# Program's first and last microseconds: input order, deferred squares, interleaved first panels, and another order of the last norm and stores

**Profile.** One profiled execution on the slowest core, in us unless ns is written; L12 is line 12 of the kernel. 1 busy time (PEld: TensorE's weight loads), 2 busy tenths in 40 slices (PEclk: granted clock), 3 DMA queues, 4 the chain that ended last, 5 costly groups with the idle time before them and its releaser, 6 DMA issues.

```text
span 2407.8 us, 35580 instructions
## 1 busy us (share of the span) xinstructions
PE 2361.4 (98%) x11542; PEld 1867.9 (78%) x11542; DVE 1115.3 (46%) x1852; ACT 880.9 (37%) x1369; POOL 1189.5 (49%) x1568
## 2 busy tenths in 40 slices
PE   8999999999999999999999999999999999999997
PEld 6776777677888888877778888888877678888885
DVE  5457755443323224536664344354346555242434
ACT  4354444454322224324333222245334243222254
POOL 5345553335555455643335646466533246555564
PEclk9999999999999999999999999999999999999998
DMA  4221112124232222321213323223321222323222
GB/s 157 88 88 49 49 45 71 53 67 130 96 105 98 85 96 96 102 91 65 97 48 102 105 88 105 87 83 109 103 74 53 88 80 96 105 89 104 88 95 88
DMA packets 62837, 211.61 MB, mean 88 GB/s; under 512 B 7008, under 2 KB 7392, under 8 KB 62736
## 3 DMA queue, kind: packets, MB, share of 16 engines
q1 hardware_dynamic: 57168, 196.21, 24.4%
q10 hardware_dynamic: 5568, 14.04, 1.7%
HBM read 208.06 MB, written 2.16 MB: 87 GB/s over the span
## 4 chain that ended last, share of the span: by engine, by line
issue 46%; POOL 39%; PE 10%; POOLq 2%; DVE 1%; ACT 1%; DMA 0%; DVEq 0%; ACTq 0%; SPq 0%
POOL w_lo L1851 38%; PE acc L278 3%; PE acc L280 3%; PE acc L279 3%; POOLq L1884 2%; PE sc L423 0%; PE pt L354 0%; PE po L372 0%; DMA x<-in_x 0%; POOL qcur L1881 0%; POOL kcur L1881 0%; POOLq L1857 0%; POOLq L1848 0%; DVE x_queries L1440 0%; DVE act_lo L1226 0%
## 5 line engine op out<-in xcount | busy, mean ns | idle before, releaser
L1851 POOL TENSOR_TENSOR w_lo<-raw,w_hi 128x256 fp32r<-128x256 f32 x1502 | 1141.9, 792 | 1189.6 <-ACT w_hi L740 1188.1
L278 PE MATMUL acc<-act_hi,w_hi 128*128 128x512 f32 x1768 | 706.6, 400 | 15.1 <-DVE act_lo L1226 10.9
L280 PE MATMUL acc<-act_hi,w_lo 128*128 128x512 f32 x1768 | 690.8, 391 | 0.0
L279 PE MATMUL acc<-act_lo,w_hi 128*128 128x512 f32 x1768 | 690.1, 390 | 0.0
L740 ACT CAST w_hi<-raw 128x1024 fp32r<-128x1024 f32 (+1 forms) x390 | 392.4, 1017 | 369.3 <-PE acc L280 214.9
L278 PE MATMUL acc<-y_hi,w_hi 128*128 128x512 f32 x1108 | 442.0, 399 | 1.0 <-POOL w_lo L1851 1.0
L280 PE MATMUL acc<-y_hi,w_lo 128*128 128x512 f32 x1108 | 433.3, 391 | 0.0
L279 PE MATMUL acc<-y_lo,w_hi 128*128 128x512 f32 x1108 | 432.8, 391 | 0.0
L278 PEld LDWEIGHTS acc<-act_hi,w_hi 128*128 128x128 f32 x1768 | 333.2, 188 | 92.5 <-issue 15.0
L280 PEld LDWEIGHTS acc<-act_hi,w_lo 128*128 128x128 f32 x1768 | 332.7, 188 | 71.3
L279 PEld LDWEIGHTS acc<-act_lo,w_hi 128*128 128x128 f32 x1768 | 333.3, 188 | 66.8 <-issue 1.9
(11 more groups left out here) (312 smaller groups left out, 2120.3 us busy)
## 6 DMA issues: line engine op xcount, KB each, us to landing
raw<-in_w_ffn_wide SPq DMA_DIRECT2D x120, 512.0 KB, 3.2
raw<-in_w_in SPq DMA_DIRECT2D x104, 512.0 KB, 3.2
raw<-in_w_rest SPq DMA_DIRECT2D x72, 512.0 KB, 3.2
raw<-in_w_gate SPq DMA_DIRECT2D x24, 512.0 KB, 3.2
raw<-in_w_ple_gate SPq DMA_DIRECT2D x16, 512.0 KB, 3.2
raw<-in_w_branch SPq DMA_DIRECT2D x24, 256.0 KB, 2.7
raw<-in_w_ffn_narrow SPq DMA_DIRECT2D x16, 384.0 KB, 3.0
x<-in_x ACTq DMA_DIRECT2D x12, 256.0 KB, 2.8
```

The source lines that it names most:

```text
L278: nc.tensor.matmul(dst, w[0], src[0], start=start, stop=False)
L279: nc.tensor.matmul(dst, w[0], src[1], start=False, stop=False)
L280: return nc.tensor.matmul(dst, w[1], src[0], start=False, stop=stop)
L1851: last = nc.gpsimd.tensor_tensor(w_lo[:, slot, cut], raw[:, slot % 2, cut], w_hi[:, slot, cut], ALU.subtract)
```

**Timings so far.**

| | before |
|---|---|
| median of 3 runs | 2404.3 us (2404.0 to 2408.57) |
| profiled execution, its own time | 2409.64 us |
| its span in the profile | 2407.8 us |
| granted TensorE clock, mean | 0.992 |
| busy: PE / PEld / DVE / ACT / POOL | 2361.4 (98%) / 1867.9 / 1115.3 / 880.9 / 1189.5 us |
| chain that ended last | issue 46%, POOL 39%, PE 10% |
| first TensorE product starts | 8.79 us |
| last product of the last gate panel starts | 2386.87 us |

**Reference program.**

```python
def first_block(x, ...):
    h = rmsnorm(x, norm_mix_g[l])
    proj = h @ w_in[l]                     # the program's first panels
    ...

def second_block(x, p, ...):
    for i in range(DEPTH_2):
        ...
        gate = jax.nn.sigmoid(rms_norm(h, ple_norm_w[i]) @ w_ple_gate[i])
        h = h + gate * (p[i] @ w_ple_proj[i])
    return rms_norm(h, final_norm_w)       # the program's last tiles

def rms_norm(x, w):
    xf = x.astype(jnp.float32)
    y = xf * lax.rsqrt(jnp.mean(xf * xf, axis=-1, keepdims=True) + NORM_EPS)
    return (y * w.astype(jnp.float32)).astype(x.dtype)
```

**Change tried.** At the start x tile 0 is loaded ahead of the parameters, and x tile 2 ahead of the second panel's weights; tiles 0 and 1 come through ScalarE's queue, the others through SyncE's. Squares and their sums run three tiles behind the high and low parts. VectorE makes the first panel's low weights in parts of 512 columns. TensorE takes tiles 0 to 4 of panel 0, then tiles 0 to 4 of panel 1, then tiles 5 to 7 for both in turn. At the end the last gate panel is evacuated ahead of the products of tile 6; squares run one tile behind the sigmoids; TensorE sums the squares of tiles 5, 6 and 7 itself; tiles 6 and 7 aren't scaled by the gain beforehand but in the final pass; VectorE scales tiles 2 to 7 and GpSimd tiles 0 and 1; and the stores go through the queues of SyncE and ScalarE, four each. The load and split of two panels behind the last one, which nothing used, is gone.

```diff
--- before.py
+++ after.py
@@ -142,6 +142,7 @@
     ret_out = [po, pt]
     mid_rstd, mid_square = kcur[:, 0, :], kcur[:, 1, :]
     last_rstd = pt[:, :]
+    last_squares = [probs_t[:, 1, :], probs_t[:, 0, :], probs[:, 1, :]]
     mid_squares = [tab[:, 0, :], tab[:, 1, :]]
     latent_bank = [acc[:, 0, :], sc[:, 1, :]]
     b_stat = [qcur[:, 0, :], qcur[:, 1, :], kcur[:, 0, :], kcur[:, 1, :]]
@@ -215,10 +216,14 @@
         @blk.sync
         def _(sp):
 
-            for j in range(2):
-                sp.dma_start(raw[:, j, :], dram["w_in1"][j]).then_inc(raw_loaded[j], 16)
-            for k in range(4, KD):
+            def load_x(k):
                 sp.dma_start(x[:, k, :], dram["x"][:, k, :]).then_inc(x_loaded[k], 16)
+
+            sp.dma_start(raw[:, 0, :], dram["w_in1"][0]).then_inc(raw_loaded[0], 16)
+            load_x(2)
+            sp.dma_start(raw[:, 1, :], dram["w_in1"][1]).then_inc(raw_loaded[1], 16)
+            for k in range(3, KD):
+                load_x(k)
             sp.dma_start(consts[:, :, :], dram["consts"]).then_inc(S("const_loaded"), 16)
             sp.dma_start(masks[:, :, :], dram["masks"]).then_inc(S("const_loaded"), 16)
             sp.dma_start(positions[:, :], dram["positions"].partition_broadcast(P)).then_inc(S("pos_loaded"), 16)
@@ -265,8 +270,10 @@
                     n = load(src, l * PER_LAYER, n, src.shape[0])
                 assert n == N_BLOCK1 + PER_LAYER
 
-            load(dram["w_in1"][0:LOOK], 0, N_PANELS, LOOK)
-            sp.wait_ge(lo_done, N_PANELS + LOOK + 2)
+            sp.wait_ge(lo_done, N_PANELS + 2)
+            for ready, i, k in (("out_ready", 1, 2), ("out_ready", 3, 4), ("out_ready_too", 1, 0), ("out_ready", 5, 6)):
+                sp.wait_ge(S(ready), i)
+                sp.dma_start(out[k * P:(k + 1) * P, :], wb[:, k, :]).then_inc(S("out_stored"), 16)
 
 
         @blk.tensor
@@ -475,7 +482,26 @@
                 nc.tensor.matmul(bank[p], c["head_mean"], src, start=True, stop=True).then_inc(S(done), 1)
 
 
-            normed_gemm(0, N_A, 12, 0)
+            def first_panel(j, k):
+                return tile_products(acc[:, j, :], j, 0, P, KD, act_in, part=range(k, k + 1))
+
+            pe.wait_ge(S("first_lo"), 1)
+            for k in range(5):
+                if k == 4:
+                    pe.wait_ge(lo_done, 3)
+                pe.wait_ge(S("norm_split"), k + 1)
+                first_panel(0, k)
+            pe.wait_ge(lo_done, 4)
+            for k in range(5):
+                first_panel(1, k)
+            for k in range(5, KD):
+                pe.wait_ge(S("norm_split"), k + 1)
+                for j in range(2):
+                    last = first_panel(j, k)
+                    if k == KD - 1:
+                        last.then_inc(gemm_done, 1)
+            norm(0)
+            gemm(0, N_A + 2, 10, KD, act_in)
             for p in range(PAIRS):
                 pe.wait_ge(acc_free, N_A + 9 + p + 4)
                 softmax_pair(p, scores_a(p), guest_panels(p * 4 + N_B, N_B), SHARES8, p, src=wv[:, p, :])
@@ -720,17 +746,19 @@
                     last.then_inc(gemm_done if m in (2, 5, 7) else S("e_done"), 1)
                 pe.wait_ge(S("e_free"), l * 8 + 8)
                 normed_gemm(layer, N_BLOCK1 + O_GATE, 8, l * 3 + 4)
-            pe.wait_ge(S("norm_added", 2), 8 * KD + KD + 1)
+            pe.wait_ge(S("norm_added", 2), 2 + 8 * KD + 5)
             nc.tensor.matmul(sc[:, 0, :], c["ones"], probs[:, 0, :], start=True, stop=False)
-            pe.wait_ge(S("norm_sq"), 8 * KD + KD)
-            nc.tensor.matmul(sc[:, 0, :], c["ones"], probs_t[:, 1, :], start=False, stop=True).then_inc(S("norm_sum"), 1)
+            for k in (5, 6, 7):
+                pe.wait_ge(S("norm_sq"), 8 * KD + k + 1)
+                last = nc.tensor.matmul(sc[:, 0, :], c["ones"], last_squares[k - 5], start=False, stop=k == 7)
+            last.then_inc(S("norm_sum"), 1)
 
 
         @blk.scalar
         def _(act):
+            act.dma_start(x[:, 0, :], dram["x"][:, 0, :]).then_inc(x_loaded[0], 16)
             act.dma_start(params[:, :], dram["params"]).then_inc(S("param_loaded"), 16)
-            for k in range(4):
-                act.dma_start(x[:, k, :], dram["x"][:, k, :]).then_inc(x_loaded[k], 16)
+            act.dma_start(x[:, 1, :], dram["x"][:, 1, :]).then_inc(x_loaded[1], 16)
             act.wait_ge(started, 1)
 
             def high(half, full, number, width=1024):
@@ -775,7 +803,7 @@
                 act.drain()
                 return nc.scalar.activation(dst, dst, ACT.Exp, scale=-0.5)
 
-            def norm_tile(r, k, odd, gains, i0=0, dst=(act_hi, act_lo, 0)):
+            def norm_high(r, k, gains, i0=0, dst=(act_hi, act_lo, 0)):
 
                 if r == 0:
                     act.wait_ge(x_loaded[k], 16)
@@ -784,12 +812,20 @@
                     settle(act)
                 nc.scalar.activation(dst[0][:, dst[2] + k, :], x[:, k, :], ACT.Copy,
                                      scale=par(gains, i0 + k)).then_inc(S("norm_hi"), 1)
+
+            def norm_square(r, k, odd):
+
                 act.wait_ge(S("norm_added", 2), r * 8 + k + 1)
                 settle(act)
                 last = nc.scalar.activation(probs_t[:, odd, :], x[:, k, :], ACT.Square)
                 if r == 2:
                     last = nc.scalar.activation(mid_squares[odd], x[:, k, :], ACT.Square, scale=par("mid_g", k))
                 last.then_inc(S("norm_sq"), 1)
+
+            def norm_tile(r, k, odd, gains, i0=0, dst=(act_hi, act_lo, 0)):
+
+                norm_high(r, k, gains, i0, dst)
+                norm_square(r, k, odd)
 
             def norm_factor(r):
                 act.wait_ge(S("norm_sum"), r + 1)
@@ -840,10 +876,17 @@
             high(0, 0, 0)
             act.wait_ge(S("param_loaded"), 16)
             for k in range(KD):
-                norm_tile(0, k, k % 2, "mix_g")
+                norm_high(0, k, "mix_g")
                 if k == 1:
                     high(0, 0, 1)
-            three_more(0, 0, N_A)
+                if k == 5:
+                    high(0, 0, 2)
+                if k > 2:
+                    norm_square(0, k - 3, (k - 3) % 2)
+            for k in range(KD - 3, KD):
+                norm_square(0, k, k % 2)
+            for j in range(2):
+                high(0, 0, 3 + j)
             norm_factor(0)
 
             act.wait_ge(S("const_loaded"), 32)
@@ -1145,26 +1188,39 @@
                 act.drain().then_inc(acc_free, 3)
                 three_more(half, full, N_BLOCK1 + O_GATE)
                 norm_factor(l * 3 + 4)
+                def last_norm(j):
+                    act.wait_ge(S("norm_x"), 8 * KD - KD + j + 1)
+                    settle(act)
+                    if j < 6:
+                        nc.scalar.activation(wb[:, j, :], x[:, j, :], ACT.Copy, scale=par("final_g", j)
+                                             ).then_inc(S("norm_hi"), 1)
+                    if j < KD - 1:
+                        act.wait_ge(S("norm_added", 2), 8 * KD + j + 1)
+                    square = probs_t[:, j % 2, :] if j < 5 else last_squares[j - 5]
+                    nc.scalar.activation(square, x[:, j, :], ACT.Square).then_inc(S("norm_sq"), 1)
+
                 for j in range(KD):
-                    if 0 < j < KD - 2:
+                    if 0 < j < KD - 2 and (l + 1 < LAYERS or LOOK + 2 + j < KD):
                         high(half, full, N_BLOCK1 + O_GATE + LOOK + 2 + j)
                     in_place(ACT.Sigmoid, "e_g", "e_gate", l * 8 + j, wb[:, j, :])
                     if j == KD - 1:
                         ln_exp_table()
                     if l + 1 < LAYERS:
                         norm_tile(l * 3 + 5, j, j % 2, "attn_w", l * KD + KD, attn_tiles(l + 1))
-                    else:
-                        norm_tile(l * 3 + 5, j, j % 2, "final_g", 0, (wb, None, 0))
+                    elif j:
+                        last_norm(j - 1)
                 if l + 1 < LAYERS:
                     three_more(half, full, N_BLOCK1 + PER_LAYER)
                     norm_factor(l * 3 + 5)
+                else:
+                    last_norm(KD - 1)
             act.wait_ge(S("norm_sum"), 9)
             nc.scalar.activation(rstd[:, :], sc[:, 0, :], ACT.Ln, bias=par("eps"), scale=1.0 / D)
             act.drain()
             nc.scalar.activation(last_rstd, rstd[:, :], ACT.Exp, scale=-0.5).then_inc(S("norm_rstd"), 1)
             nc.scalar.activation(rstd[:, :], rstd[:, :], ACT.Exp, scale=-0.5).then_inc(S("last_rstd"), 1)
-            for k in (0, 1, 6, 2, 3, 7, 4, 5):
-                act.wait_ge(S("out_ready" if k < 6 else "out_ready_too"), k + 1 if k < 6 else k - 5)
+            for ready, i, k in (("out_ready", 2, 3), ("out_ready", 4, 5), ("out_ready_too", 2, 1), ("out_ready", 6, 7)):
+                act.wait_ge(S(ready), i)
                 act.dma_start(out[k * P:(k + 1) * P, :], wb[:, k, :]).then_inc(S("out_stored"), 16)
             act.wait_ge(S("out_stored"), 16 * KD)
 
@@ -1218,18 +1274,26 @@
```

(59 more changed lines are left out.)

**Outcome.** New time over old: 0.9977, so close to no change.

| | before | after |
|---|---|---|
| median of 20 executions each | 2406.22 us (2403.6 to 2410.11) | 2401.06 us (2397.54 to 2404.92) |
| ratio after / before | | 0.9977, 95% interval 0.997 to 0.9983 |
| profiled execution, its own time / its span | 2409.64 / 2407.8 us | 2398.53 / 2396.5 us |
| granted TensorE clock, mean of the profiled span | 0.992 | 0.997 |

The kernel got 5.2 us faster by the medians (by the ratio 5.5 us, 4.1 to 7.2). The two profiled executions are 11.1 us apart by their own times: one is near the slow end of its kernel's executions, the other near the fast end. The time per end has to be read from places in the traces, not from the spans.

What follows compares the result with a forecast made beforehand. The prediction took TensorE (98% busy) to bound the kernel between its two ends, so their gains add: 3.5 us at the start, 3.6 at the finish and 0.5 for stores, 7.6 us in all, giving 2396.7 us, range 2393.5 to 2400.0.

Steps and rivals of the forecast that it cites:

- what the start gains reaches the end unchanged: Between the kernel's two ends: TensorE, 98% busy, is the bound, so the start's gain of 3.5 us should arrive in full.
- The first product at 8.2 us: Start: with the squares behind, a tile costs ScalarE little more than 0.72 us and TensorE's first product starts at about 8.2 us.
- The two panels' last product at 23.2 instead of 26.7 us: Start: the first two panels were expected to end at 23.2 instead of 26.7 us, a gain of 3.5 us.
- 49 products: Start: the rows' 49 products were said to need about 11 us at the fast pace and to take 17.9 before.
- from about 13 us: Start: from about 13 us panel 1's five waiting tiles were to keep TensorE busy without a gap.
- some of them still run slowly: Start: some products of panel 1's five waiting tiles were expected to stay slow, within the 3.5 us gain; no separate size.
- The stall of ScalarE on the third panel's weights: Start, ahead of tiles 6 and 7: would eat its gain; with finish lag kept, about 2402 us; 0.07 within 0.2%, 0.02 slower.
- The finish at 3.6 us plus 0.5 us for the stores: End: evacuating the last panel at once leaves 3.6 us after costs; two store queues give perhaps 0.5 us.
- the last pair of sum products at 2.07 us: Finish: TensorE's pair of products for a tile's sum was taken to cost 2.07 us, as in the earlier profile.
- the sum of tile 6 delay that of tile 7: Finish: TensorE's sum of tile 6 may hold up that of tile 7 by 0 to 0.7 us.
- VectorE's six scalings: End: said to be the limit once two queues issue the stores, leaving a gain of perhaps 0.5 us.
- The sum, 7.6 us: Whole kernel: start 3.5, finish 3.6 and stores 0.5 us were added to a gain of 7.6 us.

**Why the direction was right and the time wrong.**

**Main cause of the measured outcome.** The change is 5.2 us faster by the medians (2401.06 against 2406.22 us, ratio 0.9977, 0.997 to 0.9983) because both of its ends are shorter. The finish gives the larger part, 5.0 us in the traces: VectorE evacuates the last gate panel 0.04 us after its last product instead of 4.2 us after, and the last pair of sum products takes 1.12 us at full clock instead of 2.07 at half. The start gives 2.6 us behind the norm's sum: tiles and products follow more closely, and TensorE's full clock comes 3.0 us after the first product instead of 9.9. With only the start changed the ratio was 0.999 (0.9981 to 0.9999), with only the finish changed 0.9986 (0.9976 to 0.9995).

**TensorE bounds the middle, so what the start gains reaches the end unchanged: right for most of it, wrong for "unchanged".** With the start alone changed, the products up to the 5000th stayed 2.3 to 2.5 us ahead of before, and the 11500th was 1.84 us ahead. VectorE started two operations 0.36 and 0.39 us late, near 1230 and 1655 us, and TensorE, which waits for VectorE there, lost 0.2 and 0.3 us. The forecast had no such term.

**The first product at 8.2 us: wrong.** It stayed at 8.78 us. Loading tile 0 ahead of the parameters moved the parameters from 5.0 to 6.5 us, and both engines needed them. The input order seems to be worth something nevertheless: in a run of the change with the old order of loads tile 1 came 1.2 us later and the two panels ended 1.3 us later, though in other traces with the old order tile 1 came only 0.3 to 0.6 us later.

**The two panels' last product at 23.2 instead of 26.7 us: right in size (23.20 and 26.67), but not by the steps that it named.** The rows that it counts as 49 products hold 48, which at full clock start 0.227 us apart and not 0.21. TensorE was without a gap not from about 13 us but from 15.17 us, after a wait of 1.39 us for panel 0's fifth tile. And the clock's rise, which the forecast had only as "some of them still run slowly", was needed for it. Before, products were 0.43 us apart up to 18.5 us; in the change up to 11.7 us. The parts cannot be added up: with the squares put back beside their tiles and the panels interleaved nothing was gained (0.1 us late), since those products ran at half clock up to 20.6 us; with the squares behind and the panels one after the other nothing was gained either (0.27 us late at the 100th product), since the clock fell back when TensorE waited tile by tile (one trace each). Together, and with the new order of loads, they gained 3.5 us. The Trainium skill, page "TensorE: Matmul & The Clock Gate", Part 1, says that "the default state is throttled, and activity releases the throttle"; the traces agree: with the denser work the clock was full 3.0 to 4.2 us after the first product (four traces), with the old start 9.9 and 12.0 us after it.

**No cost counted at the norm's sum: wrong.** With the squares behind, their sum is ready later than the two panels. TensorE waits 0.67 us from 23.59 us on, the next product starts 1.05 us after the last where before it was 0.23, and of 3.47 us 2.59 are left. The stall of ScalarE on the third panel's weights, which was named as a danger, is there (1.49 us up to 15.19 us), but it did not eat the gain.

**The finish at 3.6 us plus 0.5 us for the stores: mis-sized both ways.** Up to the end of the last sum it gained 4.8 us (10.8 to 6.1 us), behind it 0.2. The forecast priced the last pair of sum products at 2.07 us, and let the sum of tile 6 delay that of tile 7. In fact the sums placed in the wait found the clock still full: the last pair took 1.12 us, and tile 6's pair had ended 0.3 us before tile 7's began. Of the 4.2 us of lag 0.4 were given back to the work put behind the evacuation, and 0.95 came from the pair. The stores: neither the one queue nor VectorE's six scalings were the limit, but the 16 DMA engines. They were busy 0.99 of 5.6 us before and 1.00 of 5.6 us after, at 374 GB/s both times. The page "DMA: Bandwidth & Descriptors" of the Trainium skill, "Queues, rings and completion order", says that the queues of SyncE and ScalarE each own one ring on each of the same 16 engines, and no engines of their own; the equal 5.6 us agree with that, though no run here put the stores back on one queue.

**The sum, 7.6 us, matches the ends in the traces (2.6 + 5.0), by errors that cancel: luck. The time, 2396.7 us, was wrong; 2401.06 lies outside the range up to 2400.0.** Two steps failed. The first is the starting value: the forecast subtracted from 2404.3 us, the median of three executions, where 20 have 2406.22, 1.9 us more. The second is that the middle was taken as fixed, with nothing gained or lost between the ends. VectorE's two late starts cost 0.5 us there, and 0.2 us are lost outside the profiled span. And the granted clock falls to half in some stretches, mostly between 200 and 350 us and about 1190 us, in other places from one execution to the next. Each microsecond at half clock costs about 0.32 us (an estimate, fitted over 117 executions; single stretches in the traces cost 0.2 to 0.5), which goes with a spread of 4 to 9 us among the executions of one kernel. At an equal half-clock time the change is 7.2 us faster; but in its 28 executions the middle spent on average 16.1 us at half clock, and 13.0 in 45 of before, estimated from the mean clocks. At 0.32 us each that takes 1.0 us off, and leaves 6.2, the difference of these executions' means. With 1.9, 0.5, 0.2 and 1.0 us added, 2396.7 becomes 2400.3; the last 0.8 us up to 2401.06 are within the interval of the ratio.

**What stays open.** Why the changed kernel has more half-clock time in the middle. With the start alone changed it was 12.3 us, with the finish alone 14.8, with the panels or the loads put back and the new finish 20.1 and 17.4 (the first of these has 3.4 us of its own at the start). No edit lies in the middle, the scatter of one execution is several microseconds, and the share of the finish was taken from a few traces (4.7 to 7.7 us); chance isn't excluded, and no cause is shown. Open too is why VectorE starts the two operations late; it does so in all six traces in which the start makes the first low weights in two parts, and in neither of the other two.

**What to carry to other kernels.**

When TensorE starts cold and waits for tile after tile, count the products that run at half clock, and judge edits by whether the stream becomes dense: here two edits that feed and reorder the stream were worth nothing with one of them left out, and over 3 us together. At the end of this program, sums that were moved into a wait found the clock full, and so did the last one. Before stores are spread over more queues, look whether the DMA engines are already busy throughout: here they were, and two queues gained 0.2 us. A forecast of 0.3% needs a base of more than three executions, and has to be compared by places in the trace, here by numbered products, since the spans of two single executions differ by the clock's luck in a stretch that the edit doesn't touch. The same comparison shows small losses far from the edit, here 0.5 us on VectorE.

**What the runs showed of the hardware.**

- The clock rose 3.0 to 4.2 us after the first product where tiles came every 1.1 to 1.6 us (four traces), 7.7 us after with the old order of loads, and 9.9 to 12.0 us where a tile came every 2 us (three traces).
- With the squares behind and the panels one after the other (one trace) it fell back at about 19 us, when TensorE, at full clock, had three products for each tile and waited 0.41 to 1.40 us between tiles.
- Six traces with the new finish, in which TensorE sums in between, show a last pair of sum products of 1.12 or 1.13 us, started 5.0 us after the last gate product's end; two with the old finish, in which it is idle first, show 2.07 or 2.08 us for pairs started 4.0 to 4.4 and 8.4 to 8.8 us after it.
- The stores of 2.10 MB took 5.6 us of DMA at 374 GB/s from one queue and from two, with the DMA engines busy 0.99 and 1.00 of it.
- VectorE began two operations in the middle 0.36 and 0.39 us later, for no wait that the profile shows, in six traces with the new start, and not in two with the old one.
- The middle has stretches at half clock, 10 to 21 us in all in each profiled execution, at places that recur (near 202, 236, 270, 306 and 1190 us) but not all in each execution.
